# Pooled half of the RWKV mixer's input projection: two whole pairs become quarters between the last pair and the levels of the large inverse

### Which function is being tuned?

```python
def rwkv_pool_mixer(h, w_in, mu, ...):
    y = h @ w_in                                  # 1792 shifted columns and 512 pooled ones
    ys = y[..., :SHIFT_WIDTH]
    ys = ys + (prev - ys) * mu
    r, k, v, wd, ad, gd = jnp.split(ys, RWKV_SPLITS, axis=-1)
    ...
    wlog = -jax.nn.softplus(-(w0 + jnp.tanh(wd) @ w_up)) - 0.5
    decay = jnp.exp(-jnp.exp(wlog))
    a = jax.nn.sigmoid(a0 + ad @ a_up)
    g = jax.nn.sigmoid(gd) @ g_up
    kk = hs(kf * k_k)
    kk = kk / jnp.maximum(jnp.linalg.norm(kk, axis=-1, keepdims=True), 1e-12)
    kf = kf * (1.0 + (a - 1.0) * k_a)
    ...
    o = rwkv7_scan(rf, dec, kf, vf, kk, a_h)      # the kernel solves it in chunks of 128
    bonus = jnp.sum(rf * kf * r_k, axis=-1, keepdims=True) * vf
    o = (normed(o) + bonus) * g
    u = y[..., SHIFT_WIDTH:]                      # the pooled half: used only for z
    ...                                           # means over windows of 2, 4, 8 and 16
    z = jnp.einsum('blgc,gcd->blgd', d, pool_w) * pool_scale
    return jnp.concatenate([o, z], axis=-1) @ w_out
```

### Which lines change?

Of the two pooled pairs, the first half of the first one is computed behind the last shifted pair, and the other six quarters one in each level of the large inverse, between that level's Gram product and its `products_y`. The split of the first slab of the output projection moves into the level loop too. The receptance tiles now come last among the shifted pairs; the norm of the keys, kk and nb, come earlier; the factor of the decay goes into the exponentials. The transposes of keys move to banks 6 and 7 behind the levels, the pooled windows and products behind the levels and into the steps.

```diff
@@ -158,12 +158,13 @@
-EV_ORDER = (6, 2, 3, 0, 1, 4, 5)
+EV_ORDER = (6, 2, 3, 4, 5, 0, 1)
+DECAY = float(np.exp(-0.5))
@@ -931,9 +932,11 @@
-            def __init__(self, parts, store):
+            def __init__(self, tag, parts, L, out, put, store=None):
                 self.pairs = [(sec, n) for sec, pairs in parts for n in pairs]
-                self.store = store
+                self.L, self.out, self.put, self.store = L, out, put, store
+                self.half_done, self.half_took = sem(f"half_done_{tag}"), sem(f"half_took_{tag}")
+                self.spilled = sem(f"spilled_{tag}") if store is not None else None
                 self.done = {"pe": 0, "act": 0, "dve": 0}
                 self.t0 = self.pairs[0][0].t0
...
@@ -1968,7 +1971,8 @@
         names = ("ev_small", "y_zero", "sh_sub", "sh_done", "lo_act", "lo_mm", "lo_out", "a_mm", "a_out", "g_mm", "g_out",
                  "kk_sq", "kk_sum", "kk_ms", "kk_y", "kk_ok", "bon", "bon_mm", "vr_mm", "vr_out", "ex", "ex_done", "reset_ok")
         q = {n: sem(n) for n in names}
-        LOW, KEY2, REC2, VAL2 = 0, 2, 4, 6
+        LOW, KEY2, VAL2, REC2 = 0, 2, 4, 6
+        beside_rw = Quarters("rw", [(S["ev_u"], range(2)), (S["ev_out"], range(1))], T2, banks[2:4], lambda p, j: ys[:, SHIFTED + 2 * p + j])
@@ -1999,34 +2003,33 @@
                         for k in range(RW):
                             act.wait_ge(q["a_mm"], k + 1)
                             nc.scalar.activation(nb_t[:, k], banks[4 + k][:, 0:T2], ACT.Sigmoid, bias=col("ev_a0_2", k)).then_inc(q["a_out"], 1)
+                        act.wait_ge(q["sh_done"], KEY2 + 1)
+                        for k in range(RW):
+                            ins = nc.scalar.activation(e1[:, k], k_t[:, k], ACT.Square, scale=col("ev_k_k_2", k))
+                        ins.then_inc(q["kk_sq"], 1)
                     if n == 4:
+                        act.wait_ge(q["kk_ms"], 1)
+                        nc.scalar.activation(e2[:], e1[:], ACT.Abs_reciprocal_sqrt).then_inc(q["kk_y"], 1)
+                    if n == 5:
                         for k in range(RW):
                             act.wait_ge(q["g_mm"], k + 1)
                             nc.scalar.activation(gate_t[:, k], banks[4 + k][:, 0:T2], ACT.Copy).then_inc(q["g_out"], 1)
-                        act.wait_ge(q["kk_ok"], 1)
-                        nc.scalar.activation(e1[:], kk_t[:], ACT.Square).then_inc(q["kk_sq"], 1)
-                    if n == 5:
                         act.wait_ge(q["ex"], 1)
-                        nc.scalar.activation(g_fin[:], g_fin[:], ACT.Exp)
-                        nc.scalar.activation(reset[:], log_g[:], ACT.Exp, scale=-1.0).then_inc(q["ex_done"], 1)
+                        nc.scalar.activation(g_fin[:], g_fin[:], ACT.Exp, scale=-DECAY)
+                        nc.scalar.activation(reset[:], log_g[:], ACT.Exp, scale=DECAY).then_inc(q["ex_done"], 1)
                         act.wait_ge(q["ex_done"], 1)
...
+                        nc.scalar.activation(log_g[:], log_g[:], ACT.Exp, scale=-DECAY).then_inc(q["ex_done"], 1)
+                        nc.scalar.activation(log_w[:], log_w[:], ACT.Exp, scale=-DECAY).then_inc(q["ex_done"], 1)
+
                 norm_in.on_act(act, mid_e, lambda: split_hi_ahead(act, S["ev_s"]))
                 act.wait_ge(q["y_zero"], 1)
                 act_pairs(act, S["ev_s"], take, ahead=True)
-                act_pairs(act, S["ev_u"], take_u)
+                beside_rw.first_hi(act)
+                beside_rw.on_act(act, 2)
+                for c in range(3):
+                    act.wait_ge(q["vr_mm"], c + 1)
+                    C = min(P, T2 - c * P)
+                    nc.scalar.activation(v_rw[0:C, c], banks[4 + c][0:C], ACT.Copy).then_inc(q["vr_out"], 1)
@@ -2046,15 +2049,25 @@
                         ins = nc.vector.scalar_tensor_tensor(out=ys[:, k0 + j], in0=shift[:, b, j], scalar=col("ev_mu_2", k0 + j), in1=ys[:, k0 + j],
                                                              op0=ALU.mult, op1=ALU.add)
                     ins.then_inc(q["sh_done"], 1)
+                    if n == 4:
+                        for k in range(RW):
+                            dve.wait_ge(q["kk_sum"], k + 1)
+                            ins = nc.vector.tensor_scalar(e1[:, k], banks[4 + k][:, 0:T2], 1e-24, None, ALU.max)
+                        ins.then_inc(q["kk_ms"], 1)
+                    if n == 5:
+                        inverse_root(dve, q["kk_y"], 1, e1[:], e2[:], e3[:], e3[:])
+                        link(dve, "dve", nc.vector.tensor_tensor(kk_t[:], kk_t[:], e3[:], ALU.mult))
+                        link(dve, "dve", nc.vector.scalar_tensor_tensor(out=nb_t[:], in0=kk_t[:], scalar=-1.0, in1=nb_t[:], op0=ALU.mult, op1=ALU.mult))
+                        dve.wait_ge(q["ex_done"], 3)
+                        nc.vector.tensor_tensor(kk_t[:], kk_t[:], log_w[:], ALU.mult)
+                        nc.vector.tensor_tensor(nb_t[:], nb_t[:], reset[:], ALU.mult)
                 def beside(i, n, U):
                     if n == 4:
                         dve.wait_ge(q["sh_done"], KEY2 + 1)
                         for k in range(RW):
-                            ins = nc.vector.tensor_scalar(kk_t[:, k], k_t[:, k], col("ev_k_k_2", k), None, ALU.mult)
-                        ins.then_inc(q["kk_ok"], 1)
+                            nc.vector.tensor_scalar(kk_t[:, k], k_t[:, k], col("ev_k_k_2", k), None, ALU.mult)
                         dve.wait_ge(q["lo_out"], 4)
-                        link(dve, "dve", nc.vector.tensor_scalar(log_w[:], log_w[:], -float(np.exp(-0.5)), None, ALU.mult))
                         dve.wait_ge(q["reset_ok"], 1)
                         link(dve, "dve", nc.vector.tensor_tensor_scan(flat(log_g), flat(reset), flat(log_w), 0.0, ALU.mult, ALU.add))
                     if n == 5:
@@ -2065,32 +2078,17 @@
                         for k in range(RW):
                             ins = nc.vector.tensor_scalar(e3[:, k], nb_t[:, k], -1.0, col("ev_k_a_2", k), ALU.add, ALU.mult)
                         link(dve, "dve", ins)
-                        dve.wait_ge(q["kk_ok"], 1)
+                        dve.wait_ge(q["kk_sq"], 1)
                         link(dve, "dve", nc.vector.scalar_tensor_tensor(out=k_t, in0=e3[:], scalar=1.0, in1=k_t, op0=ALU.add, op1=ALU.mult))
...
                 dve_pairs(dve, S["ev_s"], shifted, beside)
-                dve_pairs(dve, S["ev_u"], lambda i, u, U: None, beside_u)
+                beside_rw.first_lo(dve)
+                dve.wait_ge(q["sh_done"], REC2 + 1)
+                for k in range(RW):
+                    ins = nc.vector.scalar_tensor_tensor(out=bonus[:, k], in0=r_t[:, k], scalar=col("ev_r_k_2", k), in1=k_t[:, k], op0=ALU.mult, op1=ALU.mult)
+                ins.then_inc(q["bon"], 1)
+                dve.wait_ge(q["bon"], 1)
+                nc.vector.tensor_tensor(k_t, k_t, reset[:], ALU.mult)
+                nc.vector.tensor_tensor(r_t, r_t, log_g[:], ALU.mult)
                 dve.wait_ge(q["vr_mm"], 3)
                 for k in range(RW):
                     dve.wait_ge(q["bon_mm"], k + 1)
@@ -2111,29 +2109,26 @@
                             nc.tensor.matmul(out, w_up[64:P, ks], low[64:P, 0], start=True, stop=True).then_inc(q["a_mm"], 1)
                         if n == 4:
                             pe.wait_ge(q["a_out"], k + 1)
-                            nc.tensor.matmul(out, g_up[:, ks], low[:, 1], start=True, stop=True).then_inc(q["g_mm"], 1)
-                        if n == 5:
-                            pe.wait_ge(q["g_out"], k + 1)
                             pe.wait_ge(q["kk_sq"], 1)
                             nc.tensor.matmul(out, const("halves"), e1[:, k], start=True, stop=True).then_inc(q["kk_sum"], 1)
...
+                        if n == 5:
+                            pe.wait_ge(q["kk_ms"], 1)
+                            nc.tensor.matmul(out, g_up[:, ks], low[:, 1], start=True, stop=True).then_inc(q["g_mm"], 1)
                 pe_pairs(pe, S["ev_s"], x_hi, x_lo, T2, beside, norm_in, U=7)
-                pe_pairs(pe, S["ev_u"], x_hi, x_lo, T2, beside_u)
+                pe.wait_ge(q["g_out"], 4)
+                pe.wait_ge(q["sh_done"], VAL2 + 1)
+                for c in range(3):
+                    C = min(P, T2 - c * P)
+                    for k in range(RW):
+                        mm = nc.tensor.transpose(banks[4 + c][0:C, k * P:(k + 1) * P], v_t[:, k, c * P:c * P + C], ident)
+                    mm.then_inc(q["vr_mm"], 1)
+                pe.wait_ge(act_took, 2 + S["ev_u"].t0)
+                beside_rw.on_pe(pe, 2)
+                pe.wait_ge(q["bon"], 1)
+                for k in range(RW):
+                    if k < 3:
+                        pe.wait_ge(q["vr_out"], k + 1)
+                    nc.tensor.matmul(banks[4 + k][:, 0:T2], const("halves"), bonus[:, k], start=True, stop=True).then_inc(q["bon_mm"], 1)
         pre.close()
@@ -2180,6 +2175,7 @@
```

(59 more changed lines are left out.)

### What does the profiler show before the change?

One profiled execution on the slowest core, in us unless ns is written; L12 is line 12 of the kernel. 1 busy time (PEld: TensorE's weight loads), 2 busy tenths in 40 slices (PEclk: granted clock), 3 DMA queues, 4 the chain that ended last, 5 costly groups with the idle time before them and its releaser, 6 DMA issues. The chain is left out here.

```text
span 1796.1 us, 33744 instructions
## 1 busy us (share of the span) xinstructions
PE 1611.2 (90%) x14182; PEld 1534.0 (85%) x14182; DVE 1037.7 (58%) x1581; ACT 739.8 (41%) x1025; POOL 80.6 (4%) x104
## 2 busy tenths in 40 slices
PE   2999989989999889999789997799997979779997
PEld 2999979989998879999688986699996956679997
DVE  6999466877545666444687324554335365655433
ACT  2554344862214444443460103465333433446532
POOL 0111000001100001110001000000000030000000
PEclk7999999999999899999899556899998985789999
DMA  8888545432113536555330002244442510225451
GB/s 350 309 341 332 189 158 182 157 124 84 61 49 112 179 131 255 185 176 183 103 114 33 1 1 74 91 164 163 165 165 94 173 45 1 94 96 185 164 188 48
DMA packets 39194, 256.76 MB, mean 143 GB/s; under 512 B 4259, under 2 KB 5668, under 8 KB 9892
## 3 DMA queue, kind: packets, MB, share of 16 engines
q1 hardware_dynamic: 37492, 251.07, 39.7%
q10 hardware_dynamic: 1584, 3.97, 0.6%
HBM read 251.87 MB, written 3.15 MB: 142 GB/s over the span
## 5 line engine op out<-in xcount | busy, mean ns | idle before, releaser
L452 DVE TENSOR_TENSOR w_lo<-raw,w_hi 128x2048 fp32r<-128x2048 f32 (+2 forms) x203 | 456.5, 2249 | 474.7 <-ACT w_hi L444 473.8
L520 PE MATMUL bank<-x_hi,w_hi 128*128 128x256 f32 (+1 forms) x2096 | 611.2, 292 | 64.7 <-DVE x_lo L669 38.6
L522 PE MATMUL bank<-x_hi,w_lo 128*128 128x256 f32 (+1 forms) x2096 | 601.6, 287 | 0.0
L521 PE MATMUL bank<-x_lo,w_hi 128*128 128x256 f32 (+1 forms) x2096 | 601.2, 287 | 0.0
L444 ACT ACTIVATE w_hi<-raw 128x2048 fp32r<-128x2048 f32 (+2 forms) x203 | 381.5, 1880 | 424.3 <-PE bank L522 403.3
L520 PEld LDWEIGHTS bank<-x_hi,w_hi 128*128 128x128 f32 x2096 | 402.4, 192 | 73.8 <-issue 68.4
L522 PEld LDWEIGHTS bank<-x_hi,w_lo 128*128 128x128 f32 x2096 | 403.8, 193 | 0.0
L521 PEld LDWEIGHTS bank<-x_lo,w_hi 128*128 128x128 f32 x2096 | 402.5, 192 | 1.0 <-issue 0.7
L520 PE MATMUL bank<-mh_hi,w_hi 128*128 128x272 f32 (+1 forms) x512 | 149.0, 291 | 6.5 <-PEq L2607 6.5
L522 PE MATMUL bank<-mh_hi,w_lo 128*128 128x272 f32 (+1 forms) x512 | 147.7, 288 | 0.0
L521 PE MATMUL bank<-mh_lo,w_hi 128*128 128x272 f32 (+1 forms) x512 | 147.0, 287 | 0.0
(11 more groups left out here) (477 smaller groups left out, 2190.4 us busy)
## 6 DMA issues: line engine op xcount, KB each, us to landing
raw<-in_stream SPq DMA_DIRECT2D x227, 1024.0 KB, 4.8
raw<-in_stream SPq DMA_DIRECT2D x8, 768.0 KB, 4.2
gate_store<-stage ACTq DMA_DIRECT2D x8, 256.0 KB, 2.1
raw<-in_stream SPq DMA_DIRECT2D x4, 512.0 KB, 3.8
h<-in_h ACTq DMA_DIRECT2D x1, 1088.0 KB, 6.6
zt<-gate_store SPq DMA_DIRECT2D x1, 1024.0 KB, 6.9
gate<-gate_store SPq DMA_DIRECT2D x1, 1024.0 KB, 8.9
out<-h SPq DMA_DIRECT2D x8, 128.0 KB, 1.9
```

Source lines behind the costliest of these rows:

```text
L452: nc.vector.tensor_tensor(w_lo[:, s_at % 2, 0:kt], raw[:, r_at % RING, 0:kt], w_hi[:, s_at % 2, 0:kt].bitcast(F32), ALU.subtract).then_inc ...
L520: nc.tensor.matmul(out, hi, xh[:, k0 + k, 0:L], start=start, stop=False)
L521: nc.tensor.matmul(out, hi, xl[:, k0 + k, 0:L], start=False, stop=False)
L522: mm = nc.tensor.matmul(out, lo, xh[:, k0 + k, 0:L], start=False, stop=stop)
```

### How fast was the old version?

| | |
|---|---|
| median time | 1797.7 us |
| profiled execution: its time, its span | 1799.05 us, 1796.1 us |
| PE busy | 1611.2 us (90%) |
| DVE busy | 1037.7 us (58%) |
| ACT busy | 739.8 us (41%) |
| mean granted PE clock | 0.908 |

### What was predicted before the run?

VectorE was to limit the stretch ahead of the block, PE to set the pace late in the large inverse. -6.5 + 7 + 3 - 8 = -4.5 us, about -6 with less VectorE work: 1792 us, 8 times in 10 between 1778 and 1808.

### What happened to the run time?

New time over old: 1.0091, so slower.

The kernel got slower: 1817.63 us median of 11 executions (1802.2 to 1820.89) against 1798.31 us of 12 of the kernel before; ratio 1.0091, 95% interval [1.0068, 1.0115]. Two of the eleven took 1802.2 and 1803.2 us at a mean granted clock of 0.906 and 0.905, the others lie between 1813 and 1821 us at 0.895 to 0.900; that spread is why the ratio is smaller than that of the medians. The profiled execution took 1821.22 us, its span is 1819.4 us.

What follows compares the result with a forecast made beforehand.

Steps and rivals of the forecast that it cites:

- Levels 0 to 3 keep their full clock: Large inverse, levels 0 to 3: the sum took the clock as staying at 1.00 and charged nothing for its loss.
- the way to the other side: PE's idle stretch before Gram products drops the clock; levels 0 to 3 3 to 4 us longer each: 1822 us; slower 0.25.
- Levels 4 and 5 get the full clock back: Levels 4 and 5, 990 to about 1016: dense wide products keep the clock up, 26 us becomes about 18, -8 us.
- The block begins earlier by 5 to 8 us: Ahead of the block: pooled pair work leaves the path, VectorE becomes the limit; gain 5 to 8 us, summed as -6.5.
- the scaling of log_w: VectorE ahead of the block: it loses this operation, sized at about 1.3 us by its other operations of that size.
- The quarters cost 7 us: Six quarters in the levels, 1.5 us each at full clock, are 9 us; level 3's rescaling hides some, so 7 us.
- First Gram products at half clock, 3 us: Start of the block: PE idles before it and its first Gram products run at half clock, charged 3 us.

### Why was the prediction wrong?

The prediction was 1792 us, with 1778 to 1808 us as its range; the kernel took 1817.6 us, 19 us more than before.

**The main cause.** PE loses its clock at the start of the large inverse instead of near its end. (The block is the stage behind the projection: Gram products, then the six levels of the large inverse.) In the profiled execution before the change the granted clock was 1.00 (2.4 GHz) until 991 us, through levels 0 to 3; after it the clock drops to 0.50 (1.2 GHz) just before 957 us, 9 us into the block, and comes back only for a few microseconds at a time. From the block's first work to the last subtraction of the levels it takes 90.8 us instead of 62.8, and 25.8 of these 28.0 us arise up to the end of level 3. That it is mainly the clock and not the added work was shown from both sides. With three quarters of the products that moved into the levels left out, the kernel still took 1815.3 us. The kernel before, with nothing moved into the levels but PE left idle for 4.08 us right ahead of the block, took 1818.2 us, and its levels 83.6 us. And the unchanged kernel took 1817.5 and 1818.7 us in two of 19 executions, at a mean granted clock of 0.893 and 0.892, where the others had 0.903 to 0.907.

**Levels 0 to 3 keep their full clock, so that nothing is charged for them: the step that failed most.** The sum took it that the levels go on at 1.00 up to level 4, as before, and named their loss only as the way to the other side. They lost it, and this is the larger part of the 16 to 20 us that the clock is worth here (worked out below).

**Levels 4 and 5 get the full clock back, -8 us: failed too.** I took it that wide products among the small ones keep the clock up. They did not: the first quarter comes behind the level's small products and its Gram product, and the clock had fallen by then; later, 2.7 us of wide products per level lifted it only briefly. From the end of level 3 on the levels took 29.7 us, with two quarters among them, where they had taken 27.5 us without. The first quarter put into the 0.93 us gap ahead of level 0's small products went with a clock that held to 962.0 instead of 956.9 us and a time of 1812.3 us, so the place of the dense work may count, but no more than one level was won.

**The block begins earlier by 5 to 8 us: right.** It began 5.3 us earlier. VectorE became the limit there, as said, and PE waited 8.13 us for its bonus. One part was mis-sized: the scaling of log_w, put at 1.3 us, took 0.72 us in the trace before.

**The quarters cost 7 us: near, but at another price.** At the full clock six of 1.5 us are 9 us. At half clock each takes about 2.7 us (a product every 0.23 us), 16 us for six. Their net cost is less, because they also bring the clock back for moments: thinning them to a quarter of their products took 6.4 us off the levels in the profiled execution, which makes 8.5 us for the whole of them. By another pair of traces, in which the clock was low early (the changed kernel with PE's wait filled, 96.0 us, and the kernel before with PE left idle ahead of the block, 83.6 us), it is 12 us. So by this estimate 8 to 12 of the 28.0 us are the quarters, 16 to 20 the clock. Two executions of the changed kernel kept a mean clock of 0.905 and 0.906, close to before, and still took 1802 and 1803 us. They were not traced, but by their times what the quarters add to the levels is not paid by what their leaving saves ahead.

**First Gram products at half clock, 3 us: did not happen.** The bonus products ran at half clock and lifted it by 946.7 us; the Gram products had it at 1.00. The size was fair: with PE left idle ahead of the block in the kernel before, they did run at half clock, and level 0 began 11.1 us into the block instead of 7.2.

**The way to the other side is what happened.** The prediction named the half clock in levels 0 to 3 as its strongest counter case, at 1822 us, and the kernel came within 5 us of it, in part because two errors cancel: it charged 12 to 16 us for the clock and 18 us for the quarters, where 16 to 20 and 8 to 12 are nearer. Its reason, PE's idle stretch ahead, was only partly right. Idling ahead of the block is enough to lose the clock, but not needed: the kernel before, with 27 dense products ahead of the block and no added idle time, lost it at 965.5 us and took 1812.7 us at the median. Nor does filling help by itself: with the 8.13 us wait filled by dense products the clock fell at 949.4 us, after a new gap of 2.06 us, and the kernel took 1816.9 us at the median. What I had read as a state of the levels, full clock to 990 us, was a narrow balance: each of the shifts and fillings tried here upset it in its trace, and with 13 dense products ahead about half of the executions show no loss of time at all.

The Trainium skill, "TensorE: Matmul & The Clock Gate", section "What's actually happening", says that the clock is set by how busy PE has been recently, and that the judging runs freely and isn't reset when a kernel starts, so that its moment varies from run to run. The spread here is in keeping with that (1802 to 1821 us for one program, with mean clocks from 0.906 to 0.895). But a PE that the profile shows busy 8.00 of 8 us, from 966 to 974 us of the changed kernel with small products alone, stayed at 0.50, so the busy share that the profile shows does not tell the clock here.

What stays open: what exactly in the block's first products makes the clock fall at one moment and not another. The runs show that it falls 8.6 to 9.4 us after the block's start in four different programs, while the 64 small products behind the gap run or right after them, but not why the kernel before passes that point in its trace and, by their times, in most other executions. Nor was the changed kernel traced with the clock held throughout, so the quarters' price at the full clock is known only from their issue rate and from two untraced executions.

### What carries over to other kernels?

Before moving dense work away from the front of a stretch of small products, look at the granted clock of that stretch: if it is at 1.00 although the products are small, that is an asset worth 20 us here, and an idle stretch of a few microseconds ahead, or a shift of the start, can lose it. Price the change at both clocks, and give the low one more than its share when the levels already lose the clock at the end. Time such a kernel in many executions: a single one of the changed kernel could have read 1802 or 1821 us.

### What did the runs show of the hardware that was not expected?

- PE busy in every microsecond with small products (64x32 and 64x128) did not bring the clock back: busy 8.00 of 8 us at 0.50 from 966 to 974 us of the changed kernel. With twelve wide products per level it came back three times in the levels, for a few microseconds each; with three per level not once.
- In four programs (the changed kernel, the same with three quarters of the products moved into the levels left out, and the kernel before delayed by 13 or by 27 products) the clock fell 8.6 to 9.4 us after the block's start, in the same 64 small products or right behind them.
- A delay of dense work is not neutral and not proportional: 13 added products cost 0.8 us at the median, 27 cost 14 us.
- The unchanged kernel is not free of it either: in one round two of 19 executions took 1817.5 and 1818.7 us instead of about 1798, in the two others none of 25.
